# A two-layer decoder step: the front stages merged into one, expert gate and up weights loaded in halves, cache pages spread differently

## The chip, the cores and the metric

The kernel runs on one core of one Trainium2 chip. The metric is device time in microseconds of one execution. Four compute engines work beside each other: TensorE (PE in the profile; its weight loads are PEld), VectorE (DVE), ScalarE (ACT) and GpSimd (POOL). SyncE (SP) issues most DMA transfers; ACT can issue them as well. Each engine works its own instructions in order and waits for others on semaphores.

## What is computed

Two layers of a decoder run for a prompt of 512 tokens and 8 samples of 4 new tokens each (544 tokens, D_MODEL 1024), in float32. The change touches the first steps of layer 0 and the expert weights of both layers; the rest of the reference is left out here.

```python
def gdn_mixer(xn, conv_prev, state0, w_in, conv_w, a_log, dt_bias, o_gain, w_out):   # xn = rms_norm(x, gain)
    proj = xn @ w_in                      # 3072 columns q, k, v; 1024 columns z; 8 + 8 columns a, b
    ...                                   # causal convolution of 4 taps over q, k, v, silu, l2 norm of q and k
    beta = jax.nn.sigmoid(b)
    g = -jnp.exp(a_log) * jax.nn.softplus(a + dt_bias)
    o, S = gated_delta_chunked(q, k, v, g, beta, state0)     # uses cumulative sums of g in chunks of 64
    o = rms_norm(o, o_gain) * jax.nn.silu(z)
    ...
def compress(kv_rows, k_gain):            # layer 1: the cached pages of the samples, means over 32 rows
    m = kv_rows.reshape(B, L // 32, 32, 2, NSA_KV_HEADS, NSA_HD).mean(axis=2)
    ...
def hier_moe(...):                        # both layers: 32 experts, 2 of them for each token
    h = jax.nn.silu(x2 @ w_gate) * (x2 @ w_up)
    y = (h * combine) @ w_down
```

## The kernel before, in words

Tokens lie along the free dimension, features in 8 tiles (KT) of 128 partitions. A stage is a block of instructions on all engines; at its end all engines meet, SP clears the stage's semaphores, and the next block begins.

Layer 0 begins with four stages. `load_inputs` has SP load x (2.2 MB), the constants, the gains and the page table, and waits for all. `rms_norm_stage` squares the 8 tiles of x on ACT, sums each over the features with a product with ones on TensorE (2 halves of 272 tokens, 16 products), takes Ln and Exp on ACT and multiplies x on DVE into hT. `gdn_project_stage` makes 32 tiles of 128 columns, alternating between two sets of buffers (s = 0, 1): 24 conv tiles (12 rounds of two, a loop) and 8 output-gate tiles (z, written out). For each tile `product(s, i)` is 8 x 2 products; a float32 product shows as two MATMUL records. For a conv tile ACT evicts the sums (L484 to L487), DVE does four taps (L537 to L547), ACT takes Silu (L492), and POOL keeps history and tails. Behind each z tile TensorE also sums the squares of two of the 16 q and k tiles (`norms_after`), for which ACT makes Square, Ln (L510) and Exp (L514), DVE the multiplication (L556). `gdn_gates_stage` projects a and b (a product for each of 5 token tiles and 8 feature tiles, L621, with 16 columns), works out g, beta and their prefix sums over chunks in a chain over DVE, ACT and TensorE (sums L627 to L638), and stores first_sums.

Beside the projections, `PageSums` takes the 256 cached pages of the compressed branch (256 KB each): SP reads page numbers into registers and issues one load a page; DVE sums 32 rows at a time (`pages.sum`, L301). Each conv tile takes 5 pages, each z tile 7, and each of the 20 column tiles of the NSA front stage in layer 1 takes 4. There, `pages.sum` of tile m stands on DVE ahead of `normalise` or `place_values` of tile m - 1; the sums of layer 0 come back through first_sums.

The expert stage (`moe_stage`, once a layer) works 16 pairs of experts. Weights lie in three slots of two experts; SP loads three pairs early, between the tiles of the output projection (`load_piece`), and each later pair when its slot is freed: gate and up when both products of the pair three before have ended, down when that pair's down product has. On TensorE a pair is: gate and up in two halves m of the expert's columns (L2038, 64 records), turning the next pair's rows (L2021), turning h (L2049), down (L2059, 16 records). `gate up m` on TensorE is followed by ACT's Silu (L2115) of that half. The core of the waits:

```python
sp.wait_ge(ln.pe.sem, ln.pe.past("gate up 1", last_round))
for w in weights_of(pair):
    w.load_gate_up(sp, pair // MOE_SLOTS)      # one transfer of 2 MB for each expert
sp.wait_ge(ln.pe.sem, ln.pe.past("down", last_round))
for w in weights_of(pair):
    w.load_down(sp, pair // MOE_SLOTS)         # one of 1 MB
```

Of the kernel before, what the change touches and what calls it, by code (L numbers as in the profile page):

```python
# [16 lines left out]
ALU = mybir.AluOpType  # L17
# [3 lines left out]
P = 128  # L21
D_MODEL = 1024
KT = D_MODEL // P
SEQ = 512
# [233 lines left out]
def load_inputs(nc, g):  # L258

    with Stage(nc, "load") as st:  # L260
        loaded = st.sem("loaded")
        with st.block() as block:
            @block.sync
            def _(sp):
                sp.dma_start(g.xT[:, :, :], g.d["x"]).then_inc(loaded, 16)
                sp.dma_start(g.const_sets["consts"][:, :], g.d["consts"]).then_inc(loaded, 16)
                sp.dma_start(g.gains[:, :], g.d["gains"]).then_inc(loaded, 16)
                sp.dma_start(g.page_table[:, :], g.d["page_table"]).then_inc(loaded, 16)
                sp.wait_ge(loaded, 64)


# [39 lines left out]
def rms_norm_stage(nc, g, name, gain0, consts):  # L311

    with Stage(nc, name) as st:
        sq = g.hT
        rms = st.sb("rms", [P, TOKENS])
        total = st.ps("total", (P, 2, 512))
        squares = st.sem("squares")
        summed = st.sem("summed")  # L320
        logged = st.sem("logged")
        inverted, consts_in = st.sem("inverted"), st.sem("consts_in")
        ones = g.const("ones")
        with st.block() as block:
            @block.sync
            def _(sp):
                sp.dma_start(g.const_sets[consts][:, :], g.d[consts]).then_inc(consts_in, 16)
                sp.wait_ge(consts_in, 16)

            @block.scalar  # L330
            def _(act):
                for k in range(KT):
                    act.activation(sq[:, k, :], g.xT[:, k, :], ACT.Square).then_inc(squares, 1)
                act.wait_ge(summed, 1)

                act.activation(halves(rms[:, :]), total[:, :, 0:HALF], ACT.Ln, bias=g.eps[:, 0:1],
                               scale=1.0 / D_MODEL).then_inc(logged, 1)
                act.wait_ge(logged, 1)
                act.activation(rms[:, :], rms[:, :], ACT.Exp, scale=-0.5).then_inc(inverted, 1)

            @block.tensor
            def _(pe):
                for k in range(KT):
                    pe.wait_ge(squares, k + 1)
                    for a in range(2):
                        mm = pe.matmul(total[:, a, 0:HALF], ones, sq[:, k, a * HALF:(a + 1) * HALF],
                                       start=(k == 0), stop=(k == KT - 1))
                mm.then_inc(summed, 1)

            @block.vector  # L350
            def _(dve):
                dve.wait_ge(inverted, 1)
                for k in range(KT):
                    dve.scalar_tensor_tensor(out=g.hT[:, k, :], in0=g.xT[:, k, :],
                                             scalar=g.gains[:, gain0 + k:gain0 + k + 1], in1=rms[:, :],
                                             op0=ALU.mult, op1=ALU.mult)


def gdn_project_stage(nc, g):

    with Stage(nc, "proj") as st:
# [28 lines left out]
        def norms_after(i, s):  # L392

            return range(2 * (2 * i + s), 2 * (2 * i + s) + 2)

        with st.block() as block:
            @block.sync
            def _(sp):
                sp.dma_start(taps[:, :, :], g.d["taps"]).then_inc(small, 16)
                sp.dma_start(prev[:, :, :, :], g.d["conv_prev"]).then_inc(small, 16)  # L400
                for s in range(2):
                    sp.dma_start(w[s][:, :, :], g.d["gdn_w"][s]).then_inc(loaded[s], 16)
# [11 lines left out]
                def z_pages(s, i):  # L414
                    pages.load(sp, s, rounds + i, PAGES_CONV_END + (2 * i + s) * PAGES_Z, PAGES_Z)
# [9 lines left out]
                z_pages(0, 0)  # L425
                for i in range(z_rounds):
                    if i < z_rounds - 1:
                        load_weights(0, rounds + i)
                    z_pages(1, i)
                    if i < z_rounds - 1:  # L430
                        load_weights(1, rounds + i)
                        z_pages(0, i + 1)
                for s in range(2):
                    sp.wait_ge(pool_s[s].sem, pool_s[s].past("sample tail", rounds - 1))
                sp.dma_start(g.d["conv_out"], tails[:, :, :]).then_inc(stored, 16)
                sp.wait_ge(stored, 16)

            @block.tensor
            def _(pe):
# [11 lines left out]
                with pe.Fori(0, rounds) as i:  # L451
                    for s in range(2):

                        pe.wait_ge(act_s[s].sem, act_s[s].past("sample out", i - 1))
                        product(s, i)
                for i in range(z_rounds):
                    for s in range(2):
# [5 lines left out]
                        for n in norms_after(i, s):  # L463
# [9 lines left out]
            def _(act):  # L473
                act.preload_act_table_set(SILU_SET)
# [3198 lines left out]
```

## Time and profile before

| | us |
|---|---|
| median of 3 runs (lowest, highest) | 1920.76 (1918.63, 1923.81) |
| the profiled execution: its time | 1922.09 |
| its span, first to last instruction | 1920.2 |
| TensorE, DVE, ACT, POOL busy | 1590.1, 777.1, 512.7, 210.2 |
| mean granted TensorE clock | 0.897 of 2.4 GHz |
| DMA, bytes and mean rate | 445.20 MB, 232 GB/s |

The profile shows the profiled execution alone. A timeline row is: start, busy time, engine, line, operation, output <- inputs, count, and in brackets the idle time of that engine just before and what ended it. Consecutive instructions of a kind are merged into one row. A clock of 1.00 is 2.4 GHz, of 0.50 is 1.2 GHz.

### The profile page before, as it was taken

What the parts mean: (1) busy time and instruction counts of PE and PEld (TensorE: products, weight loads), DVE (VectorE), ACT (ScalarE), POOL (GpSimd) and SP (SyncE); (2) the same over time, 40 slices, a digit from 0 to 9 for tenths busy, and PEclk for the clock granted to TensorE, in tenths of its full rate; (3) what the DMA queues carried; (4) which work ended last, traced back from release to release, by engine and by line L of the source; (5) the groups of instructions that cost most, each with busy time, mean ns of one, the idle gap of its engine ahead of it and who ended that gap; (6) DMA issues with size and microseconds to landing.
All of it is one profiled execution on the core that took longest, in us unless ns stands there. A gap on an engine that the chain in (4) does not pass through costs nothing. (4 is left out here: it accounts for less than half of the span.)

```text
span 1920.2 us, 34835 instructions
## 1 busy us (share of the span) xinstructions
PE 1590.1 (83%) x12815; PEld 1158.1 (60%) x12815; DVE 777.1 (40%) x1860; ACT 512.7 (27%) x1283; POOL 210.2 (11%) x309
## 2 busy tenths in 40 slices
PE   4999997688878979878699888886777789798875
PEld 3888886577756745444578765664344467554443
DVE  1888752356642321111214336666655432311112
ACT  2111483123320111111222114777322210211110
POOL 0110000311210141111200000000000001311110
PEclk8999996888868989989799997999788889899987
DMA  3777773410005869998436461000899947599995
GB/s 129 245 254 252 257 262 131 159 67 5 5 4 228 340 249 423 423 423 370 177 132 195 167 233 46 1 2 12 330 390 390 389 160 317 225 424 424 423 418 191
DMA packets 130921, 445.20 MB, mean 232 GB/s; under 512 B 22033, under 2 KB 27666, under 8 KB 112722
## 3 DMA queue, kind: packets, MB, share of 16 engines
q1 hardware_dynamic: 114562, 423.05, 57.9%
q0 software_dynamic: 11008, 17.89, 2.5%
q10 hardware_dynamic: 5200, 2.23, 0.4%
q8 instruction: 98, 1.61, 0.3%
q14 instruction: 53, 0.43, 0.1%
HBM read 426.97 MB, written 44.42 MB: 245 GB/s over the span
## 5 line engine op out<-in xcount | busy, mean ns | idle before, releaser
L447 PE MATMUL proj_acc<-h_gdn,proj_w 128*128 128x272 f32 x1024 | 238.3, 395 | 13.8 <-DMA proj_w<-in_gdn_w 13.8
L447 PEld LDWEIGHTS proj_acc<-h_gdn,proj_w 128*128 128x128 f32 x1024 | 196.0, 192 | 54.9 <-DMA proj_w<-in_gdn_w 14.2
L2038 PE MATMUL moe_acc<-moe_weights_gu,mix 128*64 128x256 f32 x1024 | 135.1, 430 | 34.0 <-DMA moe_weights_gu<-in_w_gate_up 32.3
L2407 PE MATMUL nfront_acc<-mix,nfront_w 128*128 128x272 f32 x640 | 151.9, 397 | 0.0
L2038 PEld LDWEIGHTS moe_acc<-moe_weights_gu,mix 128*64 128x64 f32 x1024 | 88.8, 156 | 85.1 <-issue 58.5
L2407 PEld LDWEIGHTS nfront_acc<-mix,nfront_w 128*128 128x128 f32 x640 | 122.8, 193 | 26.0 <-issue 0.4
L2038 PE MATMUL moe_acc<-moe_weights_gu,moe_room 128*64 128x256 f32 x1024 | 115.4, 384 | 13.9 <-issue 13.9
L2038 PEld LDWEIGHTS moe_acc<-moe_weights_gu,moe_room 128*64 128x64 f32 x1024 | 82.3, 138 | 52.8 <-issue 26.9
L301 DVE TENSOR_REDUCE first_sums<-proj_raw 128x2560 f32 (+1 forms) x32 | 98.6, 3080 | 29.5 <-DMA proj_raw<-in_cmp_pool 29.5
L301 DVE TENSOR_REDUCE nsa_past_c<-nfront_raw 128x64 f32<-128x2048 f32 x20 | 45.7, 2286 | 121.4 <-DMA nfront_raw<-in_cmp_pool 121.4
L2835 ACT ACTIVATE patt_p<-patt_p,patt_neg_max 128x512 f32<-128x512 f32 (+3 forms) x128 | 70.3, 550 | 29.1 <-DVE patt_neg_max L2736 29.1
L2736 DVE CUSTOM_DVE_ANT_0 patt_p<-patt_scores,patt_mask 128x512 f32<-128x512 f32 (+3 forms) x128 | 55.2, 487 | 52.7 <-PE patt_scores L2667 52.7
L1803 DVE SCALAR_TENSOR_TENSOR mix<-moe_acc,moe_table,mix 128x128 f32<-128x128 f32 x32 | 11.2, 351 | 158.4 <-ACT mix L2115 158.4
L2680 PE MATMUL patt_turn<-consts,patt_p 128*128 128x128 f32 x320 | 51.2, 293 | 28.4 <-DVE patt_p L2757 25.8
L1960 PE MATMUL moe_acc<-mix,first_w 128*128 128x272 f32 x256 | 66.1, 420 | 6.0 <-PEq L221 6.0
L1859 POOL TENSOR_TENSOR moe_weights_router_w<-moe_weights_router_w,gains_sb 128x288 f32<-128x288 f32 x2 | 1.3, 667 | 632.9 <-DMA moe_weights_router_b<-in_router_b 632.9
L2059 PE MATMUL moe_total<-moe_weights_down,moe_room 128*64 128x512 f32 x256 | 59.9, 610 | 12.9 <-ACT moe_room L2120 12.9
L2059 PE MATMUL moe_total<-moe_weights_down,mix 128*64 128x512 f32 x256 | 58.5, 599 | 10.4 <-ACT mix L2120 10.4
L1960 PEld LDWEIGHTS moe_acc<-mix,first_w 128*128 128x128 f32 x256 | 51.6, 204 | 20.3 <-issue 9.1
L2680 PEld LDWEIGHTS patt_turn<-consts,patt_p 128*128 128x128 f32 x320 | 35.9, 144 | 44.1 <-DVE patt_p L2757 37.5
L1960 PE MATMUL moe_acc<-mix,moe_room 128*128 128x272 f32 x256 | 60.6, 395 | 0.0
L1692 DVE TENSOR_TENSOR xT<-moe_acc,xT 128x544 f32<-128x544 f32 x16 | 11.6, 724 | 118.1 <-PE moe_acc L1960 118.1
(552 smaller groups left out, 2691.0 us busy)
## 6 DMA issues: line engine op xcount, KB each, us to landing
moe_weights_gu<-in_w_gate_up SPq DMA_DIRECT2D x64, 2048.0 KB, 31.1
moe_weights_down<-in_w_down SPq DMA_DIRECT2D x64, 1024.0 KB, 32.5
ring_rest_kv<-in_slc_pool SPq DMA_DIRECT2D x184, 256.0 KB, 8.1
proj_raw<-in_cmp_pool SPq DMA_DIRECT2D x176, 256.0 KB, 3.7
nfront_raw<-in_cmp_pool SPq DMA_DIRECT2D x80, 256.0 KB, 3.3
ring_kv_first<-in_slc_pool SPq DMA_DIRECT2D x72, 256.0 KB, 7.9
proj_w<-in_gdn_w SPq DMA_DIRECT2D x32, 512.0 KB, 4.3
nfront_w<-in_nsa_w SPq DMA_DIRECT2D x20, 512.0 KB, 3.2
```

Of the source, the lines that this page charges most:

```text
L301: dve.tensor_reduce(self.out[:, bass.ds(at, per), :].rearrange("p g c -> p (g c)"), self.raw[s][:, 0:per, :].rearrange("p g (c t) -> p (g ...
L447: mm = pe.matmul(acc[s][:, a, 0:HALF], w[s][:, k, :], g.hT[:, k, a * HALF:(a + 1) * HALF], start=(k == 0), stop=(k == KT - 1))
L1692: dve.tensor_tensor(halves(g.xT[:, m, :]), acc[m % 2][:, :, 0:HALF], halves(g.xT[:, m, :]), ALU.add).then_inc(added, 1)
L1803: dve.scalar_tensor_tensor(out=ln.h[:, m * P:(m + 1) * P], in0=gu_bank[m][:, P:2 * P], scalar=weight.bitcast(F32), in1=ln.gate[:, m * P:(m ...
L1859: pool.tensor_tensor(router_w[:, :, :], router_w[:, :, :], gain.unsqueeze(2).broadcast_to([P, KT, n_log]), ALU.mult).then_inc(router_scale ...
L1960: mm = pe.matmul(acc[m % 2][:, a, 0:HALF], wo[m % 2][:, k, :], src[:, k, a * HALF:(a + 1) * HALF], start=(k == 0), stop=(k == KT - 1))
L2038: mm = pe.matmul(gu_bank[m][H, 0:FF], ln.xT[:, k, H], w.gu[:, k, m * FF:(m + 1) * FF], start=(k == 0), stop=(k == KT - 1))
L2059: mm = pe.matmul(y_bank[a][H, :], ln.hT[:, c:c + SLOTS], w.down[:, m, a * 512:(a + 1) * 512], start=(m == 0), stop=(m == 1))
L2407: mm = pe.matmul(acc[s][:, a, 0:HALF], w[s][:, k, :], g.hT[:, k, a * HALF:(a + 1) * HALF], start=(k == 0), stop=(k == KT - 1))
L2680: mm = pe.transpose(turn[(4 * u + m) % TURN_BANKS][:, tile(b)], p[u % P_BUFFERS][:, s, a, tile(b)], ident)
L2736: dve.tensor_tensor_reduce(p[u % P_BUFFERS][:, s, a, 0:n], scores[m][:, 0:n], mask[:, SEQ - n:SEQ], -(HD ** -0.5), 1e30, ALU.add, ALU.min, ...
L2835: act.activation(part, part, ACT.Exp, scale=-1.0, bias=neg_max[u % 2][:, m:m + 1], accum_out=sums[u % 2][:, s, a:a + 1]).then_inc(*act_e.d ...
```

## The change

- `load_inputs`, `rms_norm_stage` and `gdn_gates_stage` are gone; their work is in `gdn_project_stage`. x comes in 8 pieces, 4 issued by SP and 4 by ACT, each with a semaphore of its own. ACT squares piece by piece, DVE adds the squares of tiles 0 to 6, TensorE makes only 4 products with ones.
- The gates: a and b are projected as 16 rows by 544 tokens (8 x 2 products) ahead of the first conv product, turned back by 5 transposes behind it; the sums stand behind the second conv product. DVE's and ACT's parts stand between the first round's taps and evictions. beta is made with Exp, an addition and a reciprocal instead of Sigmoid. One table set (EXP_LN_SET) serves ACT until the first round's Silu.
- The norms of q and k behind the z tiles go 3, 3, 2, 2, 2, 2, 2, 0 instead of 2 each; DVE multiplies ahead of the page sum of a tile.
- Pages: 5 for a conv tile, 6 for each of the first six z tiles, none for the last two, 5 for a tile of the NSA front. conv_out and first_sums are stored before the end of the projection stage.
- Gate and up weights: each expert's 2 MB come as two transfers of 1 MB, one for each half m, with a semaphore each; SP requests a half when that half's product has ended, TensorE waits for each half.

```diff
-PAGES_CONV, PAGES_Z, PAGES_NSA = 5, 7, 4
+PAGES_CONV, PAGES_Z, PAGES_NSA = 5, 6, 5
+Z_PAGE_TILES = HEADS - 2
-PAGES_EARLY = PAGES_CONV_END + PAGES_Z * HEADS
+PAGES_EARLY = PAGES_CONV_END + PAGES_Z * Z_PAGE_TILES
+NORMS_BEHIND = (3, 3, 2, 2, 2, 2, 2, 0)
...
             def _(sp):
+                sp.dma_start(g.gains[:, :], g.d["gains"]).then_inc(gains_in, 16)
+                for k in range(KT // 2):
+                    sp.dma_start(g.xT[:, k, :], g.d["x"][:, k, :]).then_inc(x_in[k], 16)
+                sp.dma_start(g.const_sets["consts"][:, :], g.d["consts"]).then_inc(consts_in, 16)
+                sp.dma_start(w_ab[:, :, :], g.d["gdn_w_ab"]).then_inc(gates_in, 16)
+                sp.dma_start(rows[:, :, :], g.d["gdn_rows"]).then_inc(gates_in, 16)
+                for s in range(2):
+                    sp.dma_start(w[s][:, :, :], g.d["gdn_w"][s]).then_inc(loaded[s], 16)
+                sp.dma_start(g.page_table[:, :], g.d["page_table"]).then_inc(pages_in, 16)
                 sp.dma_start(taps[:, :, :], g.d["taps"]).then_inc(small, 16)
                 sp.dma_start(prev[:, :, :, :], g.d["conv_prev"]).then_inc(small, 16)
-                for s in range(2):
-                    sp.dma_start(w[s][:, :, :], g.d["gdn_w"][s]).then_inc(loaded[s], 16)
+                sp.dma_start(g.const_sets["gdn_consts"][:, :], g.d["gdn_consts"]).then_inc(gdn_consts_in, 16)
...
+                    last = rounds + (Z_PAGE_TILES - 1 - s) // 2
+                    sp.wait_ge(pages.dve_s[s].sem, pages.dve_s[s].past("summed", last))
+                sp.dma_start(g.d["first_sums"], g.first_sums[:, :, :]).then_inc(stored, 16)
+                sp.wait_ge(stored, 32)
...
             def _(pe):
...
+                pe.wait_ge(x_gathered, KT - 2)
+                for a in range(2):
+                    pe.matmul(total[1][:, a, 0:HALF], g.const("ones"), squares[:, a * HALF:(a + 1) * HALF],
+                              start=True, stop=False)
+                pe.wait_ge(x_squared, KT)
...
+                for k in range(KT):
+                    pe.wait_ge(x_normed, k + 1)
+                    for half in range(2):
+                        mm = pe.matmul(total[0][0:2 * HEADS, half, 0:HALF], w_ab[:, k, :],
+                                       g.hT[:, k, half * HALF:(half + 1) * HALF], start=(k == 0), stop=(k == KT - 1))
+                mm.then_inc(*pe_g.done("ab"))
+                conv_product(0, 0)
+                pe.wait_ge(dve_g.sem, dve_g.past("rows"))
+                for t, n in enumerate(rows_of):
+                    mm = pe.transpose(turned[0:n, t, :], ab_rows[:, t * P:t * P + n],
+                                      g.const("ident", 2 * HEADS)[:, 0:2 * HEADS])
+                mm.then_inc(*pe_g.done("turned"))
+                conv_product(1, 0)
+                pe.wait_ge(gdn_consts_in, 16)
+                pe.wait_ge(dve_g.sem, dve_g.past("by batch"))
...
                         product(s, rounds + i)
-                        for n in norms_after(i, s):
+                        for n in norms_behind(2 * i + s):
                             pe.wait_ge(squared, n + 1)
                             if n >= 2:
                                 pe.wait_ge(logged, n - 1)
...
             def _(act):
+                for k in range(KT // 2, KT):
+                    act.dma_start(g.xT[:, k, :], g.d["x"][:, k, :]).then_inc(x_in[k], 16)
+                act.preload_act_table_set(EXP_LN_SET)
...
+                evict(0, 0)
+                act.wait_ge(dve_g.sem, dve_g.past("magnitude"))
+                act.activation(mag[:, :, :], mag[:, :, :], ACT.Exp, scale=-1.0).then_inc(*act_g.done("exp"))
...
+                evict(1, 0)
+                act.wait_ge(dve_g.sem, dve_g.past("G new"))
+                act.activation(g.eG[:, :, :], g.G[:, :, :], ACT.Exp).then_inc(*act_g.done("eG"))
...
                 act.preload_act_table_set(SILU_SET)
+                for s in range(2):
+                    silu(s, 0)
+                with act.Fori(1, rounds) as i:
...
+                        logs(behind[0:2])
+                        logs(behind[2:])
...
             def _(dve):
...
+                gate_values()
+                conv_taps(0, 0)
+                conv_sums(0, 0)
+                conv_taps(1, 0)
+                gate_sums()
+                conv_sums(1, 0)
+                with dve.Fori(1, rounds) as i:
...
-        sp.dma_start(self.gu[:, :, :], self.g.d["w_gate_up"][self.layer][2 * MOE_SLOTS * use + self.s]
-                     ).then_inc(self.gu_in, 16)
+        sp.dma_start(self.gu[:, m, :, :], self.g.d["w_gate_up"][self.layer][2 * MOE_SLOTS * use + self.s][m]
+                     ).then_inc(self.gu_in[m], 16)
...
-                    sp.wait_ge(ln.pe.sem, ln.pe.past("gate up 1", last_round))
-                    for w in weights_of(pair):
-                        w.load_gate_up(sp, pair // MOE_SLOTS)
+                    for m in range(2):
+                        sp.wait_ge(ln.pe.sem, ln.pe.past(f"gate up {m}", last_round))
+                        for w in weights_of(pair):
+                            w.load_gate_up(sp, pair // MOE_SLOTS, m)
...
-                    for w in weights_of(pair):
-                        pe.wait_ge(w.gu_in, landed(p, pair))
                     pe.wait_ge(ln.act.sem, ln.act.past("x low", r))
                     pe.wait_ge(ln.dve.sem, ln.dve.past("x high", r))
                     for m in range(2):
+                        for w in weights_of(pair):
+                            pe.wait_ge(w.gu_in[m], landed(p, pair))
```

## Rows read from the trace of the kernel before

**Rows 1.** Timeline of the front, all engines, 0 to 62 us.

```profile
11.74 0.35 SPq L327 DMA_DIRECT2D gate_consts<-in_gdn_consts  x1
...
13.05 4.48 ACT L333 ACTIVATE h_gdn<-xT 128x544 f32<-128x544 f32 x8
...
13.76 9.50 PE L346 MATMUL norm_total<-h_gdn,consts 128*128 128x272 f32 x32 [13.76 <-ACT h_gdn L333]
...
26.01 5.65 DVE L354 SCALAR_TENSOR_TENSOR h_gdn<-xT,gains_sb,norm_rms 128x544 f32<-128x544 f32 x8 [25.15 <-ACT norm_rms L339]
...
47.03 0.40 ACT L484 ACTIVATE proj_xc<-proj_acc 128x272 f32<-128x272 f32 x1 [13.31 <-PE proj_acc L447]
...
61.70 0.40 ACT L484 ACTIVATE proj_xc<-proj_acc 128x272 f32<-128x272 f32 x1 [2.45 <-PE proj_acc L447]
```

**Rows 2.** Windows: stretch, us, busy per engine (instructions), granted clock, DMA share, GB/s.

```profile
294.00:324.00 30.00, 22.82 (x118) 22.42 (x118) 2.07 (x15) 5.46 (x11) 0.00 (x0) 0.50 0.13 51
700.00:860.00 160.00, 134.77 (x966) 78.74 (x961) 22.93 (x44) 22.95 (x66) 25.94 (x45) 0.95 1.01 423
1400.00:1500.00 100.00, 72.95 (x999) 43.01 (x999) 55.33 (x183) 27.08 (x72) 0.00 (x0) 0.83 1.05 390
```

**Rows 3.** Timeline of the gates stage and the start of the next.

```profile
294.44 0.35 SPq L610 DMA_DIRECT2D gates_w<-in_gdn_w_ab  x1
...
296.62 14.80 PE L621 MATMUL gates_proj<-gates_w,h_gdn 128*128 128x16 f32 x80 [7.80 <-DMA gates_rows<-in_gdn_rows]
...
318.47 3.58 PE L634 MATMUL gates_chunks<-gate_g,gate_consts 128*128 128x8 f32 x16
...
324.16 1.28 ACT L1214 ACT_TABLE_LOAD   x1 [1.04 <-PEq L221]
```

**Rows 4.** Timelines of the two expert stages, single engines.

```profile
688.08 0.28 ACT L2115 ACTIVATE mix<-moe_acc 128x128 f32<-128x128 f32 x1 [6.49 <-PE moe_acc L2038]
...
691.35 0.84 SPq L1508 DMA_DIRECT2D moe_weights_gu<-in_w_gate_up  x2
...
794.31 9.57 PE L2038 MATMUL moe_acc<-moe_weights_gu,mix 128*64 128x256 f32 x64 [4.31 <-DMA moe_weights_gu<-in_w_gate_up]
...
895.39 8.53 PE L2038 MATMUL moe_acc<-moe_weights_gu,mix 128*64 128x256 f32 x64 [3.08 <-DMA moe_weights_gu<-in_w_gate_up]
...
910.39 7.13 PE L2038 MATMUL moe_acc<-moe_weights_gu,moe_room 128*64 128x256 f32 x64 [0.94 <-issue]
...
1657.71 0.28 ACT L2115 ACTIVATE mix<-moe_acc 128x128 f32<-128x128 f32 x1 [6.22 <-PE moe_acc L2038]
...
1661.00 0.82 SPq L1508 DMA_DIRECT2D moe_weights_gu<-in_w_gate_up  x2
```

**Rows 5.** Timeline of the NSA front, its last value tiles.

```profile
1115.08 0.63 PE L2395 MATMUL nfront_turn<-consts,nsa_proj 128*128 128x128 f32 x4 [2.90 <-DVE nsa_v_new L2556]
...
1140.27 2.29 DVE L301 TENSOR_REDUCE nsa_past_c<-nfront_raw 128x64 f32<-128x2048 f32 x1 [2.19 <-DMA nfront_raw<-in_cmp_pool]
```

**Rows 6.** Timeline of the output-gate tiles, the first two and the last.

```profile
223.50 1.28 ACT L510 ACT_TABLE_LOAD   x1
...
224.49 7.50 PE L447 MATMUL proj_acc<-h_gdn,proj_w 128*128 128x272 f32 x32
...
224.80 1.32 ACT L510 ACTIVATE proj_norm<-proj_total,eps 128x544 f32<-128x544 f32 x2
...
286.83 2.00 PE L468 MATMUL proj_total<-proj_sq,consts 128*128 128x272 f32 x8
```

**Rows 7.** Tile view of the gate and up weights, 868 to 873 us.

```profile
L1508 SPq DMA_DIRECT2D moe_weights_gu<-in_w_gate_up x2: 328/1658/2988, 868.8 to 869.2; - x2
...
DMA to landing us min/median/max: 36.5/38.8/41.1
```

**Rows 8.** The page's costliest groups: the page sums of the NSA front.

```profile
L301 DVE TENSOR_REDUCE nsa_past_c<-nfront_raw 128x64 f32<-128x2048 f32 x20 | 45.7, 2286 | 121.4 <-DMA nfront_raw<-in_cmp_pool 121.4
```

**Rows 9.** The page's DMA issues: size of each, median us from issue to landing.

```profile
nfront_w<-in_nsa_w SPq DMA_DIRECT2D x20, 512.0 KB, 3.2
```

More of the change, by code:

```diff
@@ L452, in _ @@
+                pe.matmul(batches, g.const("ones", NEW), by_batch[:, :, :].rearrange("s b h -> s (b h)"),
+                          start=True, stop=True).then_inc(*pe_g.done("sums"))
+                with pe.Fori(1, rounds) as i:
                     for s in range(2):
-                        pe.wait_ge(act_s[s].sem, act_s[s].past("sample out", i - 1))
-                        product(s, i)
+                        conv_product(s, i)
                 for i in range(z_rounds):
@@ new lines, in _ @@
+                act.wait_ge(x_summed, 1)
+                act.activation(halves(rms[:, :]), total[1][:, :, 0:HALF], ACT.Ln, bias=g.eps[:, 0:1], scale=1.0 / D_MODEL
+                               ).then_inc(x_logged, 1)
+                act.wait_ge(x_logged, 1)
+                act.activation(rms[:, :], rms[:, :], ACT.Exp, scale=-0.5).then_inc(x_inverted, 1)
+                act.wait_ge(gates_in, 32)
+                act.activation(decay[:, :], rows[:, 0, :], ACT.Exp).then_inc(*act_g.done("rate"))
@@ L474, in _ @@
+                act.activation(g.tail[:, :, :], diff[:, :, :], ACT.Exp).then_inc(*act_g.done("tail"))
+                act.wait_ge(pe_g.sem, pe_g.past("sums"))
+                act.activation(g.e_chunk[:, :, :].rearrange("p c h -> p (c h)"), chunks, ACT.Exp)
+                act.activation(g.e_batch[:, :, :].rearrange("p b h -> p (b h)"), batches, ACT.Exp)
                 act.preload_act_table_set(SILU_SET)
                 for s in range(2):
-                    act_s[s].credit(act)
-                act.wait_ge(cleared, 2)
@@ L522, in _ @@
                 pages.credit(dve)
+                dve.memset(ab[:, :, :], 0.0)
+                dve.memset(g.G[:, TILES, :], 0.0)
+                dve.memset(diff[:, TILES, :], 0.0).then_inc(*dve_g.done("clear"))
+                for k in range(1, KT - 1):
+                    dve.wait_ge(x_squared, k + 1)
+                    if k >= 2:
+                        dve.wait_ge(x_gathered, k - 1)
+                    dve.tensor_tensor(squares[:, :], squares[:, :], sq[k % 2][:, :], ALU.add).then_inc(x_gathered, 1)
@@ L2201, in load_piece @@
                 if part < 2:
-                    w.load_gate_up(sp, 0)
+                    for m in range(2):
+                        w.load_gate_up(sp, 0, m)
                 else:
```

408 lines of the change are left out of this document (182 added, 226 removed).

## The prediction

> **What bounds the kernel now.** I read the page's slices first, to find the stages, then the window view for each stage's busy time, granted clock and DMA share, then the timelines. Three things are to be seen. The front (0 to 324 us) is bound by TensorE from the first product on, but that product ends only at 47.03 us [rows 1], behind a load, a norm and two stage boundaries; and the gates stage, 294.44 to 324.16, is a chain of small work at half clock (0.50, 1.2 GHz) beside a DMA share of 0.13 [rows 2, 3]. The two expert stages are bound by DMA: 423 GB/s and a share of 1.01 for 160 us [rows 2], while TensorE waits for gate and up weights (3 to 4 us in front of every second pair) [rows 4]. The NSA front is bound by TensorE with DMA in reserve, except where its last value tiles wait for a page sum [rows 5].
>
> Durations are those of the profiled execution, 1922.09 us with a span of 1920.2; the median of the runs shown is 1920.76, 1.3 lower, which I leave inside the range. What a measurement of this kernel can tell from no change is about 0.3%, 5.8 us.
>
> **1. Start up to the first products.** The load stage was over at 11.74 us, boundary included [rows 1]; x is some 85% of its bytes, so its eight pieces are in by about 9.5 us (estimate). Splitting them over SP's and ACT's queue adds issues (about 0.4 us each, in the shadow of the transfers) and no bandwidth. The squares take 4.48/8 = 0.56 us each, in order; the last four follow the last pieces: 12.2. DVE's six adds keep pace, so TensorE has 8 instructions where it had 32; those took 9.50 us from a cold start, 0.30 each on average, the cold ones about twice the 0.23 of a full-rate product [rows 1, 6]. I take 8 x 0.45 = 3.6: 15.8. Ln and Exp, 0.66 each [rows 6], now from one table set: 17.2. The first normalised tile 5.65/8 = 0.71 later [rows 1]: 17.9. The new gate projection is 32 instructions of 272 columns: 7.3 us at full clock [rows 6] and 9.5 cold [rows 1]; I take 8.7, nearer the cold row, because TensorE has just idled some 2 us: 26.6. The first conv product follows at full rate, 7.4: 34.0 instead of 47.03, so **-13.0**. Behind it come 5 transposes (0.5, between 0.25 and 1.1 at 0.05 to 0.22 each) and, behind the second product, 38 small instructions of prefix and chunk sums. In the gates stage 16 of them took 3.58 us at half clock, 0.22 each [rows 3]; right behind a product I take half, 4.3, with 8.5 as the upper bound. Before, the third product ended at 61.70, two products of 7.33 behind the first [rows 1]; now at 34.0 + 0.5 + 4.3 + 14.7 = 53.5. **Term 1: -8.2.** The gate chain between (copies, bias, Exp, Ln, decay) needed about 3 us, from the end of the projection at 311.42 to the chunk sums at 318.47 less 20 sums [rows 3]; the second conv product's 7.3 us covers it. The waits added to DVE and ACT queue the taps, page sums and Silu of the first round behind them; by my count DVE is done with that round at about 51 us, before the third eviction. POOL only follows.
>
> **2. Gates stage.** Its 294.44 to 324.16 goes, with the norm's stage and two boundaries; nothing of it stays at this place. **Term 2: -29.7** [rows 3]. Its store of first_sums moves in front of the stage's end, on SP behind the sums of the last tile with pages; two output-gate tiles (over 18 us) cover it. If that cover fails, SP's last wait delays the next stage by the rest of that store.
>
> **3. Output-gate tiles.** The norms move from 2 a tile to 3, 3, 2, 2, 2, 2, 2, 0. Before, 7.61 us passed from the last product's end (286.83) to the stage's end, 2.00 of them norms [rows 3, 6]; now only Silu and the boundary, about 1.5: -6.1. The two norms cost the same 1.8 earlier. But a third norm needs TensorE's bank 0 back: the third square waits for the first norm's sum (0.9 after the product), then square 0.6, Silu 0.6, table load 1.28 and Ln 0.66 [rows 6] run before TensorE may go on, at 4.2, while its two norms end at 1.8: a stall of 2.4 in tile 0, and 3.7 in tile 1, where one more table load comes first. **Term 3: -6.1 + 1.8 + 6.1 = +1.8** (0 to +5). In [rows 6] a table load of 1.28 is followed by its activation 1.30 us after it began, so a switch costs no more than its load. The Trainium skill, ScalarE: Activation LUTs, section What ACT_TABLE_LOAD costs, gives 1.28 plus a drain of 1.38 for each switch; the trace does not agree, and by the page's figure the three switches in the two stalls would add an estimated 4 us to this term. Six pages a tile instead of seven only lighten DVE and DMA there, which are hidden.
>
> **4. Halved gate and up weights.** Three pairs are loaded ahead; the stream of the other 13 starts when the first slot is freed. Before, that was the end of both halves, 691.35; the first half's Silu begins at 688.08, so its half can be requested 3.3 us sooner. In the second stage it is 1661.00 against 1657.71, again 3.3 [rows 4]. From there DMA is saturated, so its end moves by as much. At the end, the last pair's gate and up loads were issued at 868.8 and 869.2 and landed 36.5 to 41.1 us later, the second at 910.3 [rows 7], and TensorE started at 910.39 on all of it, 7.13 us [rows 4]. In halves, 2 MB at 423 GB/s are 5 us apart: the first half's 3.5 us of products run before the second half lands, so 3.5 go. Pair 14 gains in the same way (its wait of 3.08 and its 8.53 of slow products [rows 4]), so it is out of the way. 6.8 a stage; **term 4: -13.6**. Bounds: 0 for the tail, if one lagging DMA engine sets the landing of both halves, to -10 a stage, if fewer long idles keep TensorE's clock up: a 4.31 us idle was followed by a 9.57 us group instead of 7.13 [rows 4].
>
> **5. NSA front.** 20 tiles take 5 pages instead of 4: 5.2 MB more, and sums of 2.29 x 5/4 = 2.86 us [rows 8]. Two waits show. TensorE idled 2.90 us for a value tile that is queued behind a page sum on DVE [rows 5]: 0.6 for the page and 0.6 for the sum make it 4.1, **+1.2**. The last sum began at 1140.27, after the last product [rows 5]; it is two loads and two sums later, **+2.3**. Elsewhere the sums have slack. **Term 5: +3.5** (+1 to +7, the upper end if the longer idle brings half clock).
>
> **Sum:** -8.2 - 29.7 + 1.8 - 13.6 + 3.5 = -46.2; 1922.1 - 46.2 = **1876 us**.
>
> **Rivals.** *The inserted work runs cold:* sums at 0.22 each, the product behind them 2.2 slower, the projection 9.5, a cold product in the NSA front: +4.2, +2.2, +0.8, +2.4. For it: small matmuls stayed at 0.50 through the whole gates stage [rows 2]. Against: they stood behind an idle there, now behind products. Time 1886; chance 0.17. *The halves only shift waits:* the stream's end is where it was, or the tail lags: between none and half of term 4, 1883 to 1890; chance 0.15. For it: the expert stages are bound by bytes, which do not change. *The gate chain is not hidden* (a first-round wait on ACT or DVE that stops TensorE, about the length of the gates stage's small work, 15 to 25 us): about 1896; chance 0.04; so the change would not do what it says. *Slower than before:* 26 gate and up transfers of 2 MB a stage in the stream become 52 of 1 MB; if each extra transfer cost stream time, 52 more in both stages decide from 46/52 = 0.9 us each. A lone 512 KB weight load lands 3.2 us after its issue [rows 9], 1.2 of it bytes at 423 GB/s; were the other 2.0 paid in the stream, 104 us would make 1980. Against it: half the transfers in that stream are 1 MB already at 423 GB/s, and 256 KB pages stream at 390 with a share of 1.05 [rows 2]; at 2.0 us each those would be near 100. Chance 0.02. The Trainium skill, DMA: Bandwidth & Descriptors, section Anatomy of one DMA, states that fixed part as about 2.0 us a transfer; the saturated windows show that it is overlapped.
>
> **How the numbers follow.** 0.62 for the forecast, own range 1868 to 1884. The range 1864 to 1894 takes in the cold and the half-gained cases and the bounds of terms 1, 3, 4 and 5, and leaves out the last two. Faster by over 0.3% (below 1915) 0.96, within 0.3% 0.02, slower 0.02.
>
> **What would show it.** Right: the first conv eviction at 32 to 36 us, the third product's at 52 to 56; the heads stage starting at about 288 us; stalls of 2 to 4 us in the first two output-gate tiles only; the first streamed gate and up request some 3.3 us before the first pair's second half ends; TensorE waiting twice, briefly, a pair; a longer wait at the NSA front's value tiles. Wrong: half clock behind the sums, a stall of the third product for ACT, a DMA rate in the expert stages below 420 GB/s, or expert stages as long as before.

## The result and the profile after

The changed kernel takes 1898.92 us (median of six runs, 1894.26 to 1905.07), the kernel before 1920.05 (six runs, 1915.58 to 1926.33): a ratio of 0.9884, 95% interval 0.9867 to 0.9902. It is faster by 21.1 us; 44 were forecast for the median (46.2 against the profiled execution), and the time lies 5 us above the upper end of the range. The profiled execution took 1898.48 us with a span of 1896.8, so the two profiles differ by 23.4 us of span. All stretches below are read from the profiles and add up to that.

| stretch (its ends) | before | after | difference | forecast |
|---|---|---|---|---|
| start to the third conv eviction | 61.70 | 60.78 | -0.9 | -8.2 (term 1) |
| third conv eviction to the heads stage (first product) | 262.50 | 237.11 | -25.4 | -27.9 (terms 2, 3) |
| heads stage to the first load of the expert stage, layer 0 | 261.08 | 260.96 | -0.1 | 0 |
| expert stage 0, first load to last down product | 337.93 | 334.19 | -3.7 | -6.8 (term 4) |
| NSA front, to the first attention product | 223.14 | 233.73 | +10.6 | +3.5 (term 5) |
| attention, to the first load of expert stage 1 | 408.95 | 409.92 | +1.0 | 0 |
| expert stage 1, first load to last down product | 334.65 | 330.66 | -4.0 | -6.8 (term 4) |
| results, to the end | 30.25 | 29.45 | -0.8 | 0 |

The front of the changed kernel, from the timelines of ACT and of TensorE (answers to [rows 1]):

```profile
8.39 0.66 ACT L514 ACTIVATE proj_sq<-xT 128x544 f32<-128x544 f32 x1 [2.07 <-DMA xT<-in_x]
9.77 2.17 ACT L514 ACTIVATE proj_sq<-xT 128x544 f32<-128x544 f32 x3 [0.73 <-DMA xT<-in_x]
...
13.77 0.66 ACT L514 ACTIVATE proj_sq<-xT 128x544 f32<-128x544 f32 x1 [0.17 <-DVE proj_norm L605]
...
37.81 0.40 ACT L529 ACTIVATE proj_xc<-proj_acc 128x272 f32<-128x272 f32 x1 [17.75 <-issue]
...
60.78 0.40 ACT L529 ACTIVATE proj_xc<-proj_acc 128x272 f32<-128x272 f32 x1 [6.95 <-PE proj_acc L435]
```

```profile
14.65 2.15 PE L447 MATMUL proj_total<-proj_norm,consts 128*128 128x272 f32 x4 [14.65 <-DVE proj_norm L605]
...
21.02 9.18 PE L458 MATMUL proj_total<-h_gdn,proj_w_ab 128*16 128x272 f32 x32 [2.49 <-DVE h_gdn L609]
...
45.47 0.28 PE L472 MATMUL proj_total<-gate_g,gate_consts 128*128 128x8 f32 x2
...
49.57 0.69 PE L479 MATMUL proj_total<-proj_by_batch,consts 32*128 32x64 f32 x2
```

The windows of the same kernel around the gate sums (columns as in [rows 2]):

```profile
46.00:48.00 2.00, 2.00 (x21) 1.96 (x20) 1.97 (x6) 0.42 (x3) 1.19 (x3) 1.00 0.75 223
48.00:50.00 2.00, 2.00 (x15) 1.98 (x14) 1.56 (x4) 0.00 (x0) 0.00 (x0) 0.76 0.36 147
50.00:52.00 2.00, 2.00 (x6) 1.53 (x6) 1.67 (x5) 1.36 (x5) 0.00 (x0) 0.50 0.79 268
```

Two things are to be seen. The last piece of x is squared at 14.43 us, 2.2 later than forecast, because the second and third pieces land late (idles of 2.07 and 0.73 us for DMA), six squares of 0.66 us follow, and the last three of them wait 0.17 us each for DVE's adds, which take 0.8. And the gate sums, 45.47 to 50.2, take about what was forecast, but the granted clock falls while they run, from 1.00 to 0.50 (2.4 to 1.2 GHz), with TensorE busy all the time; the third conv product, which follows, needs 10.6 us (50.19 to its eviction) instead of 7.4. Of the 9.2 us by which the first product is earlier, that takes a third and the sums themselves half.

The output-gate tiles of the changed kernel, timeline of TensorE (answers to [rows 3, 6]):

```profile
226.20 1.84 PE L498 MATMUL proj_total<-proj_sq,consts 128*128 128x272 f32 x4 [2.46 <-ACT proj_norm L572]
227.84 8.54 PE L435 MATMUL proj_acc<-h_gdn,proj_w 128*128 128x272 f32 x32
...
242.10 1.16 PE L498 MATMUL proj_total<-proj_sq,consts 128*128 128x272 f32 x4 [3.88 <-ACT proj_norm L572]
...
288.92 7.50 PE L435 MATMUL proj_acc<-h_gdn,proj_w 128*128 128x272 f32 x32
297.89 0.38 PE L899 MATMUL heads_bank_a<-gate_eG,consts 128*128 128x32 f32 x2 [1.47 <-PEq L221]
```

The gates stage is gone, and the two stalls are 2.46 and 3.88 us where 2.4 and 3.7 were forecast. What was not in the sum is what a stall leaves behind: the norm and the product after the first one take 1.84 and 8.54 us, where half of a tile's 2.00 us of norms and 7.50 [rows 6] would do at full clock (the granted clock was 0.63 and 0.51 in the two windows from 226 to 230 us). Behind the second, longer stall the product took 7.50 again, so the slow work does not follow every stall.

The first expert stage of the changed kernel: timelines of SP and TensorE (answers to [rows 4]), the windows of both stages [rows 2], and the tile view of the last two down loads.

```profile
661.42 4.29 SPq L1534 DMA_DIRECT2D moe_weights_gu<-in_w_gate_up  x4
```

```profile
889.39 3.65 PE L2086 MATMUL moe_total<-moe_weights_down,moe_room 128*64 128x512 f32 x16 [0.41 <-ACT moe_room L2147]
```

```profile
690.00:850.00 160.00, 135.49 (x966) 77.13 (x966) 22.91 (x44) 23.80 (x66) 25.34 (x44) 0.97 1.02 419
1660.00:1820.00 160.00, 137.82 (x1006) 79.30 (x1004) 23.54 (x45) 24.37 (x67) 25.96 (x44) 0.98 1.02 420
```

```profile
L1538 SPq DMA_DIRECT2D moe_weights_down<-in_w_down x2: 2134/2144/2155, 857.7 to 859.9; - x2
...
DMA to landing us min/median/max: 27.8/28.2/28.5
```

The same view of the kernel before, its last two down loads:

```profile
L1512 SPq DMA_DIRECT2D moe_weights_down<-in_w_down x2: 1175/1641/2107, 874.4 to 875.6; - x2
...
DMA to landing us min/median/max: 38.4/39.0/39.7
```

Both forecast gains are there. The first streamed request comes 102.6 us after the stage's first load (558.85 to 661.42) instead of 106.1, so 3.5 earlier. From the last down landing (taken as last issue plus longest time, 859.9 + 28.5 = 888.4) to the end of the last down product (889.39 + 3.65) pass 4.6 us instead of 7.9 (875.6 + 39.7 = 915.3 to 923.21), so 3.3 less. But between these two points the stream of the same 13 pairs takes 227.0 us (661.42 to 888.4) instead of 223.9 (691.35 to 915.3, up to 1.2 less if the longer time is the first load's): some 3.1 longer, at 419 GB/s where 423 stood before, with the DMA share still above 1.

The NSA front: timelines of TensorE and SP of the changed kernel (answers to [rows 5]; 1049.21 is a second wait of the same kind, 5.37 us before the change), and the tile view of the page table.

```profile
1049.21 0.64 PE L2409 MATMUL nfront_total<-nfront_sq,consts 128*128 128x32 f32 x2 [7.68 <-ACT nfront_sq L2478]
...
1088.41 1.09 PE L2423 MATMUL nfront_turn<-consts,nsa_proj 128*128 128x128 f32 x4 [5.23 <-DVE nsa_v_new L2584]
...
1089.50 9.48 PE L2435 MATMUL nfront_acc<-mix,nfront_w 128*128 128x272 f32 x32
...
1123.68 1.08 PE L2423 MATMUL nfront_turn<-consts,nsa_proj 128*128 128x128 f32 x4 [7.64 <-DVE nsa_v_new L2584]
```

```profile
1075.33 0.34 SPq L2326 DMA_DIRECT2D nfront_w<-in_nsa_w  x1
1078.25 2.40 SPq L278 DMA_DIRECT2D nfront_raw<-in_cmp_pool  x5
```

```profile
L274 SPq TENSOR_LOAD <-page_table_sb x20: 524/1067/1080, 946.0 to 1111.2; - x20
```

The same place in the kernel before, timelines of TensorE and SP and tile view of the page table (the middle wait, 2.90, is in [rows 5]):

```profile
1077.19 0.64 PE L2381 MATMUL nfront_total<-nfront_sq,consts 128*128 128x32 f32 x2 [5.37 <-ACT nfront_sq L2450]
...
1143.60 0.69 PE L2395 MATMUL nfront_turn<-consts,nsa_proj 128*128 128x128 f32 x4 [3.40 <-DVE nsa_v_new L2556]
```

```profile
1104.33 0.34 SPq L2298 DMA_DIRECT2D nfront_w<-in_nsa_w  x1
1106.21 1.88 SPq L292 DMA_DIRECT2D nfront_raw<-in_cmp_pool  x4
```

```profile
L288 SPq TENSOR_LOAD <-page_table_sb x20: 294/299/323, 976.3 to 1132.9; - x20
```

Each idle of TensorE is 2.3 to 4.2 us longer than before (7.68 for 5.37, 5.23 for 2.90, 7.64 for 3.40). SP stands between a product's end and the page sum: it issues the weight load, reads the page numbers into registers, issues the pages. From the end of the weight load to the first page 1.54 us passed with four pages (1104.67 to 1106.21) and 2.58 with five (1075.67 to 1078.25), since the read itself takes 1.07 us (median) instead of 0.30; the issues take 2.40 instead of 1.88. That is 1.6 us ahead of the landing which no term held.

### The profile page after: what moved, and what is told of

Its sections match the earlier page's. It is cut to its first block and busy times, and to the rows that moved or that the text cites. A ratio compares the mean times of both kernels' runs of the same rounds, so it can differ in the third digit from the quotient of the medians.

```text
span 1896.8 us, 34692 instructions
## 1 busy us (share of the span) xinstructions
PE 1570.7 (83%) x12748; PEld 1125.4 (59%) x12748; DVE 783.2 (41%) x1867; ACT 512.1 (27%) x1280; POOL 210.4 (11%) x309
## 5 line engine op out<-in xcount | busy, mean ns | idle before, releaser
L2065 PE MATMUL moe_acc<-moe_weights_gu,mix 128*64 128x256 f32 x1024 | 118.9, 389 | 18.2 <-issue 12.8
L2065 PEld LDWEIGHTS moe_acc<-moe_weights_gu,mix 128*64 128x64 f32 x1024 | 81.0, 140 | 60.7 <-issue 34.8
L2065 PEld LDWEIGHTS moe_acc<-moe_weights_gu,moe_room 128*64 128x64 f32 x1024 | 77.3, 137 | 49.6 <-issue 20.3
L287 DVE TENSOR_REDUCE nsa_past_c<-nfront_raw 128x80 f32<-128x2560 f32 x20 | 56.4, 2820 | 120.5 <-DMA nfront_raw<-in_cmp_pool 120.5
L287 DVE TENSOR_REDUCE first_sums<-proj_raw 128x2560 f32 (+2 forms) x30 | 87.5, 2918 | 0.0
L2086 PE MATMUL moe_total<-moe_weights_down,mix 128*64 128x512 f32 x256 | 68.2, 682 | 6.2 <-ACT mix L2147 5.5
```

The source lines that it names most:

```text
L287: dve.tensor_reduce(self.out[:, bass.ds(at, per), :].rearrange("p g c -> p (g c)"), self.raw[s][:, 0:per, :].rearrange("p g (c t) -> p (g ...
L2065: mm = pe.matmul(gu_bank[m][H, 0:FF], ln.xT[:, k, H], w.gu[:, m, k, :], start=(k == 0), stop=(k == KT - 1))
L2086: mm = pe.matmul(y_bank[a][H, :], ln.hT[:, c:c + SLOTS], w.down[:, m, a * 512:(a + 1) * 512], start=(m == 0), stop=(m == 1))
```

## The experiments

Stretches are compared with those of the changed kernel's profile, since most parts are worth less than its runs scatter (0.6%); ratios are to the kernel before.

**Two norms behind each tile.**

```diff
-NORMS_BEHIND = (3, 3, 2, 2, 2, 2, 2, 0)
+NORMS_BEHIND = (2,) * HEADS
```

> The changed kernel with two norms behind each of the eight output-gate tiles, as before the change. Theory: the stalls of 2.46 and 3.88 us and the half-clock work behind them (2.2 us) in the first two tiles are the price of the third norm and vanish; the tail from the last product to the heads stage grows back from 1.4 to about 7.6 us. From the end of the first output-gate product to the heads stage 76.1 becomes about 71.8, so some 4 us less in all. Rival: ACT, busy 69 of these 85 us, sets the pace of these tiles whatever the order of the norms; then the stalls only move and the stretch stays at 75 to 77 us.

The last tile's norms and the start of the heads stage, timeline of TensorE:

```profile
284.38 2.00 PE L498 MATMUL proj_total<-proj_sq,consts 128*128 128x272 f32 x8
292.08 0.61 PE L899 MATMUL heads_bank_a<-gate_eG,consts 128*128 128x32 f32 x2 [5.70 <-PEq L221]
```

No tile stalls any more, and from the end of the first output-gate product (220.22) to the heads stage it is 71.9 us instead of 76.1: 4.3 less, as expected. The tail is 5.7 us of idle instead of 1.47. The order 3, 3, 2, 2, 2, 2, 2, 0 costs more than it saves. The ratio of the whole, 0.9894 (0.9874 to 0.9914), is too wide to show 4 us.

**Page numbers read early.**

```diff
                 for m in lanes:
+                    numbers = pages.numbers(PAGES_EARLY + m * PAGES_NSA, PAGES_NSA)
                     if m + 2 < NSA_TILES:
                         sp.wait_ge(product_done, m + 1)
```

> The changed kernel, with SP reading a column tile's five page numbers in the NSA front before it waits for the product, so that the first page load is issued right behind the weight load and not 2.6 us later. Bytes, loads and sums are the same. Theory: the NSA front lost 10.6 us because SP's own reading and issuing (5.3 us a tile) stands in series ahead of each landing; then the idles of 7.68, 5.23 and 7.64 us become about 5, 2.7 and 1 to 4, the product behind the second one runs at full clock again, and the stage from the last down product to the first attention product falls from 233.7 to 221 to 226 us, some 8 to 12 us less in all. Rival: the fifth page's bytes and the longer sum are what is late (as forecast, page and sum 0.6 each a wait): the stage stays within 1.5 us of 233.7.

Timelines of TensorE and SP, and windows behind the weight load of 1077.34:

```profile
1050.21 0.64 PE L2415 MATMUL nfront_total<-nfront_sq,consts 128*128 128x32 f32 x2 [5.75 <-ACT nfront_sq L2484]
...
1089.96 1.08 PE L2429 MATMUL nfront_turn<-consts,nsa_proj 128*128 128x128 f32 x4 [4.77 <-DVE nsa_v_new L2590]
...
1120.71 1.09 PE L2429 MATMUL nfront_turn<-consts,nsa_proj 128*128 128x128 f32 x4 [4.08 <-DVE nsa_v_new L2590]
```

```profile
1077.34 0.34 SPq L2332 DMA_DIRECT2D nfront_w<-in_nsa_w  x1
1077.87 2.40 SPq L283 DMA_DIRECT2D nfront_raw<-in_cmp_pool  x5
```

```profile
1079.00:1080.00 1.00, 1.00 (x7) 0.80 (x6) 1.00 (x2) 0.00 (x0) 0.00 (x0) 1.00 1.02 375
...
1081.00:1082.00 1.00, 1.00 (x6) 0.84 (x5) 0.00 (x0) 0.00 (x0) 0.00 (x0) 1.00 1.01 258
```

The first page is issued 0.19 us behind the weight load, and the stage takes 227.8 us: 5.9 of the 10.6 come back, less than the 8 to 12 expected, but far from the rival's nothing. So SP's serial read is a good half of it. What is left, 4.7 us over the kernel before, is near the forecast's 3.5 for page and sum: the three idles are 0.4, 1.9 and 0.7 us longer than before the change, and behind the second one TensorE is still slow (8.54 for 7.50), where full clock was expected. That idle fell only to 4.77, not to 2.7. With the pages right behind the weights the DMA share is 1.01 to 1.03 for three us, which may be what holds it up; that was not tried. The median is 1892.73 us (0.9858, 0.984 to 0.9876), the lowest of the single edits.

**Both experts of a pair in one transfer, rows of 16 KB; the same in two transfers; the same with rows of 8 KB.** The first lays the halves m of two experts side by side; the second splits it by partitions; the third keeps the single transfer and reads from the old layout.

```diff
-        sp.dma_start(self.gu[:, m, :, :], self.g.d["w_gate_up"][self.layer][2 * MOE_SLOTS * use + self.s][m]
+        sp.dma_start(self.gu[:, m, :, :, :], self.g.d["w_gate_up"][self.layer][MOE_SLOTS * use + self.s // 2][m]
```

```diff
+        for part in (slice(0, P // 2), slice(P // 2, P)):
+            sp.dma_start(self.gu[part, m, :, :, :], self.g.d["w_gate_up"][self.layer][MOE_SLOTS * use + self.s // 2][m][part]
```

```diff
+        sp.dma_start(self.gu[:, m, :, :, :],
+                     self.g.d["w_gate_up"][self.layer][MOE_SLOTS * use + self.s // 2][m].rearrange("e p k n -> p e k n")
```

> The changed kernel with the gate and up weights of the two experts of a pair laid side by side, so that a half m of both is one transfer of 2 MB with contiguous rows of 16 KB a partition (now two transfers of 1 MB with rows of 8 KB); requests and waits at the same places. Theory: the stream of 13 pairs lengthened by 3.1 us in a stage (223.9 to 227.0 from the first streamed request to the last down landing) because its gate and up rows became half as long; it comes back to about 224, the DMA rate from 419 to 423 GB/s, and each expert stage gets some 3 us shorter, 6 in all. Rival 1: it is the number of transfers; then the same here (this run alone can't tell the two apart, the next can). Rival 2: the stream is longer because two streams of requests now overlap differently with TensorE's other traffic, whatever their shape: it stays at 227 and nothing is gained.

> As the run with both experts side by side, rows of 16 KB, but each half m is issued as two transfers of 1 MB, one for 64 partitions each, so that the number of transfers is that of the changed kernel again (52 gate and up transfers in a stage's stream). If the length of the rows decides: stream about 224 us, rate about 423 GB/s, as with one transfer. If the number of transfers decides (0.12 us for each of the 26 more): stream about 227 us and 419 GB/s, as in the changed kernel.

> As the run with both experts in one transfer of 2 MB a half, but from the layout of the changed kernel: rows of 8 KB again, 26 gate and up transfers in a stage's stream as before the change. If the length of the rows decides, the DMA rate over 160 us of the stream is 419 to 420 GB/s and the stream 226 to 227 us, as in the changed kernel; if the number of transfers decides, 423 to 424 GB/s and about 224 us, as with the long rows.

Windows of the streams: one transfer with rows of 16 KB,

```profile
690.00:850.00 160.00, 135.52 (x985) 74.10 (x984) 22.59 (x43) 23.52 (x65) 25.93 (x44) 0.98 1.01 424
1660.00:1820.00 160.00, 137.39 (x1016) 76.98 (x1012) 23.30 (x45) 23.97 (x67) 28.31 (x48) 0.99 1.01 423
```

one transfer with rows of 8 KB,

```profile
690.00:850.00 160.00, 136.02 (x970) 74.09 (x972) 22.12 (x43) 23.00 (x65) 25.97 (x44) 0.96 1.02 420
1660.00:1820.00 160.00, 139.16 (x1005) 76.74 (x1000) 22.94 (x44) 23.99 (x67) 28.07 (x48) 0.97 1.02 420
```

and rows of 16 KB in two transfers of 64 partitions:

```profile
700.00:1000.00 300.00, 177.19 (x998) 91.15 (x998) 23.63 (x45) 24.54 (x67) 26.04 (x44) 0.80 1.02 228
```

With 26 gate and up transfers in the stream both times, the rate is 423 to 424 GB/s with rows of 16 KB and 420 with rows of 8 KB, which the 52 transfers of the changed kernel also gave (419, 420). The same windows of the other runs agree: 419 to 420 in four more with short rows, 423 in the combined run with long ones. The length of the rows decides, not the number of transfers. In the third run the row in SBUF is 16 KB long too, which alone did not help: the piece that is contiguous in the weights' array is what is 8 KB long there. The stream of stage 0 takes between 223.5 and 224.5 us with the long rows (request at 660.52, last issue at 844.4, landing 39.6 to 40.6 later), and the stages 331.6 and 329.4 us instead of 334.2 and 330.7: 3.8 of the 6 expected. The median is 1896.26 (0.9877, 0.9859 to 0.9895); one run with the short rows took 1896.28, so the whole does not tell the two apart. The rates do, and the stream of stage 0: with the short rows it takes 226.9 us (request at 659.86, last issue at 857.3, landing 29.5 later), as expected for them, and the stages 333.9 and 330.0. The run with two transfers could not tell what it was made for, since it brought something larger: with the gate and up transfers over 64 partitions the rate of the whole stream falls to 228 GB/s, at a share of 1.02, and the whole takes 2312 us (1.2045, 1.2013 to 1.2076). The Trainium skill, SBUF — State Buffer, section Can I just issue two DMAs to hit both halves?, says that two transfers to the two partition halves serialize and that only one transfer over all 128 partitions reaches all 16 ports; the rate, 228 for 424 GB/s, agrees.

**Pages as before.**

```diff
-PAGES_CONV, PAGES_Z, PAGES_NSA = 5, 6, 5
-Z_PAGE_TILES = HEADS - 2
+PAGES_CONV, PAGES_Z, PAGES_NSA = 5, 7, 4
+Z_PAGE_TILES = HEADS
```

> The changed kernel with the pages spread as before the change: 5 a conv tile, 7 behind each of all eight output-gate tiles, 4 a tile of the NSA front. Theory: the NSA front goes back to 223 us from 233.7 (10 to 11 us less; the forecast had put this part at 3.5), and the end of the front grows by 0 to 8 us, because the last tile's sum and the store of first_sums (4.4 us) now follow the last product. Rival: the longer NSA front comes from something else in the change; then it stays at 232 us or more.

The end of the front, timelines of TensorE and SP:

```profile
312.56 0.61 PE L899 MATMUL heads_bank_a<-gate_eG,consts 128*128 128x32 f32 x2 [12.90 <-PEq L221]
```

```profile
286.05 12.62 SPq L278 DMA_DIRECT2D proj_raw<-in_cmp_pool  x14
306.79 0.33 SPq L423 DMA_DIRECT2D first_sums_d<-first_sums  x1
```

The NSA front falls to 223.7 us, so the fifth page is 10.1 of its 10.6. But the front's end now idles 12.9 us instead of 1.47, more than the 0 to 8 us expected, for the pages and sums of the last tiles and the store behind them. The new spread of pages saves about 11 us in one place and costs 10 in the other; the ratio is 0.9893 (0.987 to 0.9916), not told apart from the changed kernel.

**Sums between products.**

```diff
-                conv_product(1, 0)
...
+                            if 2 * k + a >= BETWEEN_FROM:
+                                for small in between[(2 * k + a - BETWEEN_FROM) * BETWEEN:
+                                                     (2 * k + a - BETWEEN_FROM + 1) * BETWEEN]:
+                                    small()
...
+                conv_product(1, 0, sums)
```

With BETWEEN_FROM 5 and BETWEEN 2, two sums stand ahead of each product from the sixth on.

> The changed kernel with the 19 prefix and chunk sums of the gates issued by twos between the products of the second conv tile, instead of in a row behind it; nothing else moves. Theory: a row of 19 sums of 8 columns, 4.7 us, is what brings TensorE to the lower clock, so that the third conv product takes 10.5 us instead of 7.4; spread between products of 272 columns they don't, and the third product's eviction comes at 57 to 58 us instead of 60.8, with all conv tiles behind it, 3 us less in all. Rival: the idle of 2.5 us and the slow projection ahead of the first conv product, or the work's sum, bring the lower clock at this time whatever the order; then the eviction stays at 60 to 61 us.

Windows behind the last sum (49.66 us), and the third product's eviction in the timeline of ACT:

```profile
48.00:50.00 2.00, 2.00 (x14) 1.77 (x13) 0.00 (x0) 0.00 (x0) 0.00 (x0) 1.00 0.05 17
50.00:52.00 2.00, 2.00 (x10) 1.67 (x10) 0.00 (x0) 0.75 (x3) 0.00 (x0) 1.00 0.00 0
```

```profile
58.75 0.40 ACT L539 ACTIVATE proj_xc<-proj_acc 128x272 f32<-128x272 f32 x1 [0.17 <-PE proj_acc L440]
```

The clock stays at 1.00 through the sums and the product behind them. The other profiles bear this out: in all seven with the sums in a row, the changed kernel's included, the clock falls to 0.50 while they run, in the combined run, which also has them between products, it does not. The second product with its sums started 0.9 later here (38.95 for 38.03), and the first output-gate product ended at 219.71 instead of 221.75: from the one to the other 180.8 us instead of 183.7, 3.0 less, as expected. The eviction itself came at 58.75, late for ACT's own work, which cost nothing further on. The median does not show it (1902.53; 0.9905, 0.9888 to 0.9923): the stretches from the NSA front to the end, with the same instructions, were 6.9 us longer in this profile.

**Combined.** The norms, the early page numbers, the long rows and the sums between products together, and

```diff
-PAGES_CONV, PAGES_Z, PAGES_NSA = 5, 6, 5
-Z_PAGE_TILES = HEADS - 2
+PAGES_CONV, PAGES_Z, PAGES_NSA = 5, 8, 4
+Z_PAGE_TILES = HEADS - 1
```

> The changed kernel with four things together: two norms behind each output-gate tile, both experts of a pair in one transfer with rows of 16 KB, the gate sums between the products of the second conv tile, and page numbers read early in the NSA front; and the pages spread 5, 8 and 4, none in the last output-gate tile. Expected against the changed kernel: norms 4.3 less, NSA front 10 to 13 less, expert stages 4 to 6 less, gate sums 3 less: a span of 1870 to 1876 us instead of 1896.8, a ratio to the kernel before of 0.975 to 0.978. Rival: the stretches give back to each other what they gain (the output-gate tiles with 8 pages wait for pages, the store of first_sums shows): 1880 to 1890 us.

The NSA front's waits, timeline of TensorE:

```profile
1032.99 0.64 PE L2425 MATMUL nfront_total<-nfront_sq,consts 128*128 128x32 f32 x2 [4.12 <-ACT nfront_sq L2494]
...
1068.96 0.63 PE L2439 MATMUL nfront_turn<-consts,nsa_proj 128*128 128x128 f32 x4 [2.15 <-DVE nsa_v_new L2600]
...
1097.90 0.63 PE L2439 MATMUL nfront_turn<-consts,nsa_proj 128*128 128x128 f32 x4 [2.13 <-DVE nsa_v_new L2600]
```

1874.21 us (five runs, 1871.12 to 1874.9), ratio 0.9758 (0.9742 to 0.9774), span of the profiled execution 1869.8: faster than both kernels, with the ratio within and the span 0.2 us below what was expected. The NSA front takes 219.5 us (223.1 before the change), the heads stage begins at 290.75 (297.89), the expert stages take 331.8 and 330.1.

## Why the prediction was wrong, step by step

The direction and each mechanism's place were right, the size was not: 46.2 us against 23.4 of span. Of the signs of being wrong that it named, two came: half clock behind the sums, and a DMA rate of 419 GB/s in an expert stage. The misses are 7.3 in term 1, 2.5 in terms 2 and 3, 5.9 in term 4 and 7.1 in term 5; they make the 22.8.

- **Term 1** failed at "now at 34.0 + 0.5 + 4.3 + 14.7 = 53.5". The first product was evicted at 37.81, not 34.0: 2.2 of it are the squares (the third piece of x in only at about 9.7, 0.66 each and not 0.56, and DVE's adds, at 0.8 each, did not keep pace), 0.5 the products with ones (4.1 for 3.6), 0.4 the first normalised tile, 0.4 the projection, the rest small. Then the third product ran mostly at half clock, 3.2 us; the sums were 4.7 for 4.3. The gate chain was hidden as forecast: the sums began at 45.47, right behind the second product. The first rival had this product (2.2 was its price). The run with the sums between products shows that the row of sums is the cause.
- **Term 2** held: the stage is gone, the store of first_sums was hidden. In the run with two norms a tile, as before the change, the stretch from the third conv eviction to the heads stage is 232.8 us (59.25 to 292.08), 29.7 less than the 262.5 before. The run with the pages as before shows how much hung on that cover.
- **Term 3** had the stalls right to 0.2 us. The term was +1.8 and measured +4.3, inside its own bounds of 0 to +5; the step that failed is the sum that let the work behind a stall run as before (behind the first 8.54 for 7.50 and 1.84 for 1.00, behind the second 1.16 for 1.00). Two norms a tile would have been better by those 4.3 us.
- **Term 4** failed at "From there DMA is saturated, so its end moves by as much". Restart (3.5 for 3.3) and tail (3.3 for 3.5) came as worked out; the stream became some 3.1 us longer in stage 0. The rival that set a price on the extra transfers looked at the right place for the wrong reason. Its counter-argument, that 1 MB transfers already streamed at 423 GB/s, compared sizes of transfers; what changed was the contiguous row a partition receives, 16 KB to 8. By number it would be 3.1/26 = 0.12 us a transfer, far from the 0.9 that would have made the change useless.
- **Term 5** failed at "0.6 for the page and 0.6 for the sum". The steps on DVE and DMA were there; SP's serial part, 1.04 us more of reading and 0.52 more of issuing, was not, although each queue that a step passes was to be counted. It comes three times on TensorE's path, not twice (the wait that had been 5.37 us was not among the rows), at the end for three tiles behind each other (15 issues in 14.2 us). The three idles are 8.9 us longer together, and behind the second TensorE was slow where it had not been (9.48 for 7.50); behind the first it had been slow before the change as well (9.75, now 8.73). The page and the sum themselves were priced about right: with SP's reads out of the way 4.7 us are left for the 3.5 forecast.

The traces show more of the read of page numbers than its median. Of the changed kernel's 44 reads of five numbers, the 11 whose first number stands at a multiple of four in the table (counted from 0) took 0.52 to 0.55 us (one 0.76), all others 1.06 to 1.09. The reads of four in the kernel before all start at such places, and in the combined run seven reads of eight, which do too, took 0.52 to 0.54 us (one 1.59). So where a read starts counts here, and not only how many numbers it takes. What stays open is why, and where the 2.1 us of term 4 go that the long rows do not bring back. Neither was tried.

## What to carry to other kernels

Where a transfer is split for an earlier start, keep the contiguous row of a partition as long as it was, by laying two such halves side by side in the array: the earlier start is then gained without a loss of rate. Price an added load on the queue that issues it as well: there, register reads and issues stood in series with whatever waited for the landing. Leave room in a forecast for the lower clock behind a stall or a row of small products; it came behind some stalls (8.54 us behind one of 2.46, 9.48 behind one of 5.23) and not behind others (7.50 behind one of 3.88). Here, small products cost 3 us less between large ones than behind them.

## What the runs showed of the hardware

- The granted clock can fall from 1.00 to 0.50 while the profile shows TensorE busy: it fell while a row of 38 records of 8 columns (64 the last two) ran, 4.7 us, in all seven profiles that have this row, and it stayed at 1.00 in both where the same records stood between products of 272 columns. The Trainium skill, TensorE: Matmul & The Clock Gate, section HAM oscillation — how this bites in real kernels, names idle gaps as the cause; here the profile shows none.
- Saturated weight streams ran at 423 to 424 GB/s with gate and up rows of 16 KB and at 419 to 420 with 8 KB, with 26 or 52 gate and up transfers, at a share of 1.01 and 1.02. The down weights came in rows of 8 KB in all of them.
- Gate and up transfers over 64 partitions, two in place of one over 128, brought the stream to 228 GB/s in place of 424, at a share of 1.02.
- Reading five page numbers into SP's registers took 1.07 us, or 0.52 to 0.55 where the first stood at a multiple of four in the table; four numbers from such places took 0.30.
